# Weight units in groups of four instead of pairs, in a ring of twelve

## The diff under test

Four units that are used one after another lie together in memory, 32 KB per partition, and are loaded by one transfer of 4 MB into a third of the ring. The first four units and the last 40 are single loads; the semaphores and the waits follow.

```diff
-PAIRS = 6
-RAW = 2 * PAIRS
+QUAD, QUADS = 4, 3
+RAW = QUAD * QUADS
...
-    singles = np.concatenate([stream[:2], stream[SINGLE_FROM:]])
-    pairs = stream[2:SINGLE_FROM].reshape(SINGLE_FROM // 2 - 1, 2, P, UNIT)
-    return singles, np.ascontiguousarray(pairs.transpose(0, 2, 1, 3))
+    singles = np.concatenate([stream[:QUAD], stream[SINGLE_FROM:]])
+    quads = stream[QUAD:SINGLE_FROM].reshape(SINGLE_FROM // QUAD - 1, QUAD, P, UNIT)
+    return singles, np.ascontiguousarray(quads.transpose(0, 2, 1, 3))
...
-            if u < 2:
+            if u < QUAD:
                 return single_full[u], 16
             if u >= SINGLE_FROM:
                 turn, slot = divmod(u - SINGLE_FROM, RAW)
-                return single_full[slot], 16 * (turn + 1 + (slot < 2))
-            turn, slot = divmod(u // 2, PAIRS)
-            return pair_full[slot], 16 * (turn if slot == 0 else turn + 1)
+                return single_full[slot], 16 * (turn + 1 + (slot < QUAD))
+            turn, slot = divmod(u // QUAD, QUADS)
+            return quad_full[slot], 16 * (turn if slot == 0 else turn + 1)
...
-            def load_pair(pair):
-                free(2 * pair)
-                free(2 * pair + 1)
-                slot = 2 * (pair % PAIRS)
-                sp.dma_start(raw[:, slot:slot + 2, :], w_pairs[pair - 1]).then_inc(pair_full[pair % PAIRS], 16)
+            def load_quad(quad):
+                for i in range(QUAD):
+                    free(QUAD * quad + i)
+                slot = QUAD * (quad % QUADS)
+                sp.dma_start(raw[:, slot:slot + QUAD, :], w_quads[quad - 1]).then_inc(quad_full[quad % QUADS], 16)
...
-            load_single(1)
-            for pair in range(1, PAIRS):
-                load_pair(pair)
-            for pair in range(PAIRS, SINGLE_FROM // 2):
-                load_pair(pair)
+            for u in range(1, QUAD):
+                load_single(u)
+            for quad in range(1, QUADS):
+                load_quad(quad)
+            for quad in range(QUADS, SINGLE_FROM // QUAD):
+                load_quad(quad)
             for u in range(SINGLE_FROM, N):
                 load_single(u)
```

More of the change, by code:

```diff
@@ L230, in given @@
         return nc.dram_tensor(name, list(shape), F32, kind="ExternalInput").ap()
-    w_pairs, w_singles = given("w_pairs", SINGLE_FROM // 2 - 1, P, 2, UNIT), given("w_singles", N - SINGLE_FROM + 2, P, UNIT)
+    w_quads, w_singles = given("w_quads", SINGLE_FROM // QUAD - 1, P, QUAD, UNIT), given("w_singles", N - SINGLE_FROM + QUAD, P, UNIT)
     params_d = given("params", P, N_PARAMS)
@@ L347, in over_tiles @@
             return v.unsqueeze(1).to_broadcast([v.shape[0], n, v.shape[1]])
-        pair_full = [sem(f"pair_full{n}") for n in range(PAIRS)]
+        quad_full = [sem(f"quad_full{n}") for n in range(QUADS)]
         single_full = [sem(f"single_full{n}") for n in range(RAW)]
@@ L443, in load_single @@
                     sp.wait_ge(*full(u - FLIGHT[u]))
-                source = w_singles[u if u < 2 else u - SINGLE_FROM + 2]
+                source = w_singles[u if u < QUAD else u - SINGLE_FROM + QUAD]
                 if u < N - 1:
@@ L1247 @@
     conv_w, conv_b = np.asarray(conv_w)[0], np.asarray(conv_b)[0]
-    singles, pairs = weight_stream(w_in, np.asarray(w_a)[0], np.asarray(w_b)[0], np.asarray(w_out)[0], np.asarray(w_up)[0],
+    singles, quads = weight_stream(w_in, np.asarray(w_a)[0], np.asarray(w_b)[0], np.asarray(w_out)[0], np.asarray(w_up)[0],
                            np.asarray(w_down)[0])
@@ L1274 @@
         maps.append({
-            "w_pairs": pairs, "w_singles": singles, "params": params, "w_gate": w_gate, "b_gate": b_gate, "b_av": b_av, "sink_rows": sink_rows,
+            "w_quads": quads, "w_singles": singles, "params": params, "w_gate": w_gate, "b_gate": b_gate, "b_av": b_av, "sink_rows": sink_rows,
             "x_own": np.ascontiguousarray(seq[Q0:].T.reshape(KT, P, NQ).transpose(1, 0, 2)), "x_token": np.ascontiguousarray(every), "token_on": on, "att_mask": att, "causal": causal_mask(),
```

## The program it belongs to

```python
xn = rmsnorm(h, g_pre_mix)
z = xn @ w_in + b_in                       # 2048 x 12,816
mq, mk, mv, mi, mf, mo, aq, ak, av, ga, gb = split_sections(z)
hm = mlstm_chunkwise(mq, mk, mv, mi, log_sigmoid(mf))   # 8 heads
ya = head_norm(hm) * sigmoid(mo)
yb = swa_sink_attention(aq, ak, av, sinks)              # 32 heads, window 128
y = (sigmoid(ga) * (ya @ w_a) + sigmoid(gb) * (yb @ w_b)) @ w_out
h = h + rmsnorm(y, g_post_mix)
u = causal_conv3(rmsnorm(h, g_pre_ffn) @ w_up)          # 2048 x 11,264
h = h + rmsnorm((gelu(gate) * val) @ w_down, g_post_ffn)
```

## Baseline

| | before |
|---|---|
| time, median of 3 (lowest) | 889.99 us (889.41) |
| profiled execution: its time / span of the slowest core | 887.58 us / 885.9 us |
| PE busy | 714.0 us (81%) |
| DVE / ACT busy | 182.2 / 94.5 us |
| HBM read | 297.17 MB, 336 GB/s over the span |
| share of the weights' and inputs' queue (q1) | 97.7% of 16 engines' span |
| pair loads: count, size, median from issue to landing | 119, 2048 KB, 28.9 us |
| single loads: count, size, median from issue to landing | 41, 1024 KB, 12.3 us |

### One profiled run, no edit

The page is one execution under the profiler, slowest core; times in us unless marked ns, Lnnn a source line. Parts: engine busy times, 40 slices in busy tenths (PEclk is TensorE's granted clock), DMA queues, the critical chain, the costliest instruction groups (busy, mean ns, idle before and its releaser), DMA issues.

```text
span 885.9 us, 10972 instructions; the slowest of 8 cores (881.5 to 885.9 us)
## 1 busy us (share of the span) xinstructions
PE 714.0 (81%) x3947; PEld 285.8 (32%) x3947; DVE 182.2 (21%) x507; ACT 94.5 (11%) x221; POOL 6.6 (1%) x21
## 2 busy tenths in 40 slices
PE   1798999999999999776895966877877777577675
PEld 0354655553433435322232222222222222111022
DVE  0223044322311120021102312221222221000001
ACT  1420013211110000020001100000000000000000
POOL 1000000000000000000000000000000000000000
PEclk9599999999999999989888999899889998755555
DMA  8999999999999999999999999999999999999995
GB/s 231 351 343 345 345 340 341 338 347 329 345 345 344 350 342 348 343 324 348 347 345 348 345 347 340 328 350 349 348 342 347 348 338 330 347 347 346 322 344 203
DMA packets 24823, 298.14 MB, mean 337 GB/s; under 512 B 2999, under 2 KB 3324, under 8 KB 3972
## 3 DMA queue, kind: packets, MB, share of 16 engines
q1 hardware_dynamic: 23984, 296.64, 97.7%
q10 hardware_dynamic: 788, 0.80, 0.4%
HBM read 297.17 MB, written 0.26 MB: 336 GB/s over the span
## 4 chain that ended last, share of the span: by engine, by line
DMA 51%; PE 44%; DVE 2%; issue 1%; ACT 1%; SPq 0%; POOL 0%; DVEq 0%; POOLq 0%; ACTq 0%
DMA raw<-w_pairs 35%; PE ps_acc L1012 25%; DMA raw<-w_singles 16%; PE ps_fold L1084 4%; PE ps_x L1171 3%; PE ps_x L1144 2%; PE ps_x L1048 2%; PE ps_x L1026 2%; PE ps_x L1023 1%; PE ps_x L1112 1%; PE ps_acc L1006 1%; PE ps_x L1185 1%; DVE keys L832 0%; PE ps_x L1205 0%; PE ps_x L1196 0%
## 5 line engine op out<-in xcount | busy, mean ns | idle before, releaser
L1012 PE MATMUL ps_acc<-raw,op_x 128*34 128x512 f32 x1280 | 320.9, 638 | 86.8 <-DMA raw<-w_pairs 58.0
L1012 PEld LDWEIGHTS ps_acc<-raw,op_x 128*34 128x34 f32 x1280 | 75.1, 116 | 268.3 <-issue 266.0
L749 DVE COPY folded_in<-ps_acc 34x512 f32<-34x512 f32 (+2 forms) x59 | 39.9, 677 | 352.6 <-PE ps_acc L1012 252.6
L1009 PE MATMUL ps_acc<-raw,g_op 128*32 128x512 f32 x264 | 58.8, 984 | 35.0 <-DMA raw<-w_singles 28.9
L551 ACT COPY folded_in<-ps_acc 34x512 f32<-34x512 f32 (+2 forms) x59 | 33.3, 565 | 382.2 <-PE ps_acc L1012 282.4
L1084 PEld LDWEIGHTS ps_fold<-fold_two,folded_in 128*128 128x128 f32 x416 | 56.5, 211 | 50.1 <-issue 49.8
L1012 PE MATMUL ps_acc<-raw,op_b 128*34 128x512 f32 x256 | 62.9, 628 | 7.9 <-DMA raw<-w_pairs 7.6
L1084 PE MATMUL ps_fold<-fold_two,folded_in 128*128 128x34 f32 x416 | 62.3, 298 | 1.3 <-DVE folded_in L749 1.3
L1012 PE MATMUL ps_acc<-raw,op_a 128*34 128x512 f32 x128 | 33.4, 664 | 13.4 <-DMA raw<-w_pairs 6.9
L1006 PE MATMUL ps_acc<-raw,p_x 128*34 128x256 f32 x256 | 30.0, 381 | 6.6 <-DMA raw<-w_pairs 4.1
L1009 PEld LDWEIGHTS ps_acc<-raw,g_op 128*32 128x32 f32 x264 | 7.6, 136 | 77.9 <-issue 77.5
(11 more groups left out here) (210 smaller groups left out, 401.4 us busy)
## 6 DMA issues: line engine op xcount, KB each, us to landing
raw<-w_pairs SPq DMA_DIRECT2D x119, 2048.0 KB, 28.9
raw<-w_singles SPq DMA_DIRECT2D x41, 1024.0 KB, 12.3
x_tok<-x_token SPq DMA_DIRECT2D x2, 1024.0 KB, 16.0
raw<-w_singles SPq DMA_DIRECT2D x2, 512.0 KB, 7.2
x_last<-x_token SPq DMA_DIRECT2D x1, 512.0 KB, 20.3
x_own<-x_own SPq DMA_DIRECT2D x1, 272.0 KB, 5.1
params<-params ACTq DMA_DIRECT2D x1, 265.0 KB, 5.3
w_gate<-w_gate ACTq DMA_DIRECT2D x1, 256.0 KB
```

The costliest lines, as they stand in the source:

```text
L749: nc.vector.tensor_copy(folded_in[64:64 + r, n % 2, 0:width], ps_acc[n % 2][64:64 + r, 0:width]).then_inc(evac_down, 1)
L1009: last = nc.tensor.matmul(acc[OWN * kk:OWN * (kk + 1), :], g_op[:, k, :], w_k, start=(q_ == 0), stop=(q_ == per - 1))
L1012: last = nc.tensor.matmul(acc[64 * half:64 * half + NQ, :], operand[name][:, k, :], w_k, start=(k < 2), stop=(k >= KT - 2))
```

## On the chip

Run time stayed within half a per cent, up by 0.38%.

| | before | after |
|---|---|---|
| time, median of 16 | 889.57 us | 893.7 us |
| ratio | | 1.0038, 95% interval 1.003 to 1.0047 |
| profiled execution: its time / span of the slowest core | 887.58 / 885.9 us | 892.33 / 890.7 us |
| spans of the cores, lowest to highest | 881.5 to 885.9 us | 880.5 to 890.7 us |
| PE busy | 714.0 us | 722.0 us |

The change costs 0.38%, 0.0038 x 889.6 = 3.4 us. Of the 16 executions behind each median of the table, five before and four after were disturbed (the cores of a die at a lower granted clock, 913 us and more); the ratio leaves them out, and the times in the experiments are medians of the executions under 905 us. Four of the profiled cores ended later than 886 us, and core 1 earlier than any core before: the cores have spread.

A forecast was written before the change was run, and what follows sets the result against it. The prediction took the kernel to be bound by its weight stream and summed 890 + 3 (the stall) + 0 to 1 (the hand-over) = about 893 us; it forecast 892.5 us, range 887 to 902.

The forecast's parts named there:

- The stream bounds the kernel, and a late issue leaves it hungry.: Weight stream behind the first stage: DMA engines 99 to 100% busy; late group issue at 68 to 118 us stalls it.
- a stall of 3 to 4 us: At 68 to 118 us: 12.2 us needed, 10.1 had, 2.1 us short; with transfer start-up 3 to 4 us.
- It counts once.: After the first stall every later group has that much more time; later median pair has 28.9 us, so nothing stalls.
- No rate is won by doubling the pieces.: Weight stream: halving pieces to 8 KB per partition cost no rate, so none is expected from doubling; 341 to 347 GB/s.
- At most 1 us at the hand-over.: Singles at the end: one waits for the whole last group with one 3 us transfer in flight; at most 1 us.
- TensorE keeps up later.: Waiting for whole groups, TensorE does four units in about 9 us of the 12.2 us a group streams.
- the feared 911 us: Later groups: TensorE at lower clock, 14.1 against 12.2 us over some 10 of 33 groups, adds 20 us; slower by over 2%: 0.04.

The follow-up runs named there:

- the late issue alone: Kernel before, still loading pairs, but both pairs of a group of four issued only when all four places are free; ratio 1.0033 (1.0021 to 1.0046).
- the late start of TensorE alone: Kernel before, pairs issued as before, but TensorE waits for a group's second pair before taking the first; ratio 1.0024 (1.0013 to 1.0034).

## Review

### Why the prediction was right, and what it had wrong inside

**The main cause.** The change made the kernel 0.38% (3.4 us) slower, because a transfer of 4 MB is issued only when all four of its places are free, and up to 300 us TensorE frees them too late for that: the DMA engines then stood idle for 1.6 + 2.6 + 3.4 = 7.6 us in the mean of the cores, where before it had been 0.1 us. With groups of four in this stage alone, on another chip, the kernel was 3.2 us slower (medians; the interval of its ratio, 0.9993 to 1.0055, is wide), with pairs merely issued in fours 0.33% (0.21 to 0.46%). A gap at the hand-over to the single loads adds about 1.9 us, and the larger transfers give back 3.0 us where the stream alone sets the pace.

**The stream bounds the kernel, and a late issue leaves it hungry.** This step of the prediction was right. A group must land at least 12.2 us after its issue for the stream to go on; before, loads from 68 to 118 us landed after 10.1 to 18.9 us, and the forecast of a stall of 3 to 4 us there followed. The stage cost 3.2 us.

**"It counts once."** This step failed, though the time doesn't show it. The prediction held that once the stream is late every later group has time enough, and took for it the median of all pairs, 28.9 us from issue to landing. From 200 to 300 us the median was 19.6 to 22.3 us, by core, and the shortest 15.7 to 18.2 us; the idle time of the changed kernel was the longest of all there, 3.4 us. The prediction had left out the other half of the ring: TensorE, at full load there, was busy for 4.4 us less between 110 and 200 us (6.1 on the slowest core), because it waited for whole groups, was late from then on, and freed its places late a second time. With the late issue alone there was no idle time from 200 to 300 us, with the late start of TensorE alone there was none either; in all four runs that had both there was, 1.6 to 3.4 us. That it takes both is shown; the size is only argued: 16 to 18 us less 4 us is 12 to 14, close to the 12.2 us that a group needs.

**Idle time is not lost time one for one.** With groups of four in the early stage alone 4.8 us of idle engines made 3.2 us. On the first chip, where the whole change idled for 7.6 us, the rate from 60 to 340 us fell from 343.6 to 337.9 GB/s in the mean of the cores, which is 4.7 us of that stretch. While one core stood still others moved more: 423 GB/s on core 2 in a stretch of 5 us after its own gap, while core 3, next to it, had fallen to 180 and was at 301. Fourteen such stretches of the changed kernel moved more than 400, up to 439; in the kernel before none moved more than 377, and with all at work the mean is 342 to 345. The Trainium skill says in "HBM Reference", section "Specifications (TRN2)", that the two cores of a pair share a memory's 716 GB/s and that one streaming alone goes well above its 358; the trace agrees in kind, with up to 439 over 5 us. What remains is paid by the core that had the worse gaps: with groups of four in the early stage the cores of a pair ended 4.2 us apart against 1.7, the mean core lost 1.7 us and the slowest 3.4.

**"No rate is won by doubling the pieces."** Wrong, and a term of the sum: it was sized 0 and measured -3.0 us. It was read from singles of 1 MB that streamed at 347 GB/s in one stretch of one core, which is no finer than the effect. In the means of eight cores pairs moved 343.3 GB/s from 340 to 500 us and groups of four 346.8; with groups of four from 340 us on, and the first four single loads freed of their wait for a landing, the kernel took 895.2 us against 898.1. The Trainium skill, in "DMA: Bandwidth & Descriptors", section "Bandwidth", has transfers of 16 MB near 425 GB/s and of 1 MB at 341, each for one core alone; no run here shows such a step, only the 1% or less named here with all cores streaming. Whether the 32 KB pieces or the halved count of transfers does it was not tried, nor pairs without those four waits; 1.8 to 2.8 us of the 3.0 can be read from the rate.

**"At most 1 us at the hand-over."** Mis-sized. A load that waits for a unit five places back to land now waits for the last 4 MB as a whole, with one 1 MB load in flight. That was seen, and the 3 us of that load were taken as nearly enough cover. The idle time was 1.9 us (2.5 on another chip), and taking these waits off brought about 1.9 us (1.5 by the plain times, which come from two chips).

**TensorE keeps up later.** Right in the main: on the profiled core its clock was granted at 0.88 from 400 to 500 us before and after, and in the mean of the cores at 0.896 before and 0.875 after from 340 to 740 us, and the feared 911 us, from a TensorE that stays at the lower of its two clock levels, did not come.

So the time, with 892.5 us forecast (the prediction's own sum, 890 + 3 + 0 to 1, gives 893 to 894) and a cost of 3.4 us measured, was right partly because two errors offset each other: a gain of 3.0 us that wasn't expected, and against it the hand-over's 1.9 us, put at no more than 1, and the second stall, left out. That is luck. The split adds up to the 2.1 us that the chip of the last runs measured, while on the first chip the whole costs 3.4 us. The gaps are longer there: 7.6 us of idle time from 60 to 300 us against 4.6 in the same kernel on the other chip. The kernel before also had less to spare there, a shortest time to landing of 15.7 to 18.2 us from 200 to 300 us where another chip, on which the stream is 1% slower, showed 18.5 to 22.3. That a faster stream leaves less slack is argued, not tested.

### What to carry to other kernels

Making the transfers of a ring larger makes both of its ends coarser: the last place must be free before anything is issued, and the last byte must have landed before anything is used. Compare the shortest time from issue to landing, in the stage where the consumer lags, with the time that the new transfer takes to stream; where it is shorter, keep the small transfers in that stage, and take the large ones where only the stream sets the pace. The comparison finds the first stall and not all of them: from 200 to 300 us the shortest time was 15.7 us and more against 12.2, and the changed kernel stalled there too, since the change had made the consumer late. So ask for a margin of the consumer's new lag (4 us here) on top. A throttle that waits for the landing of "the unit five back" changes its meaning when units land four at a time.

### What the runs showed of the hardware

- With all eight cores streaming, 4 MB transfers of 32 KB per partition in place of 2 MB ones of 16 KB over some 400 us took 3.0 us off the kernel (0.33% of it), together with four waits taken off. The DMA engines were shown busy for 1.00 of the time with both sizes, at 343.8 GB/s before and 346.0 after from 340 to 740 us: the busy share doesn't show this.
- Where the cores had gaps, a core's stream ran at more than 400 GB/s, up to 439, in 14 stretches of 5 us, against about 344 in the mean and 377 at most with no gaps. The traces of the cores start each at its own zero, so the match in time is rough.
- TensorE's wait for fours alone cost 0.24% with no DMA idle time at all in its trace, by a rate lower by 1 to 1.5 GB/s than with the late issue. It stays open why.
